# A transformer layer on eight cores: four of VectorE's weight units move from the key blocks to the value units in the ring's order

**Profile.** How to read it: one execution, slowest core, us unless ns; L and a number is a source line. 1 busy time by engine, 2 the same in 40 slices (tenths; PEclk the granted TensorE clock), 3 DMA queues, 4 the chain that set the end, 5 groups by cost and what they waited for, 6 DMA issues and landing times.

```text
span 1106.4 us, 11581 instructions; the slowest of 8 cores (1098.9 to 1106.4 us)
## 1 busy us (share of the span) xinstructions
PE 914.4 (83%) x4398; PEld 452.0 (41%) x4398; DVE 446.5 (40%) x790; ACT 200.6 (18%) x645; POOL 243.1 (22%) x327
## 2 busy tenths in 40 slices
PE   0489999899899999999999765764578776899976
PEld 0134444454344444445575212213335654445432
DVE  3720067554233210222442001565998777900000
ACT  4211112110000000321111002021117876100000
POOL 2000000000000000000000000018968998445520
PEclk9879999999999999999999998985889999689999
DMA  8999999999998999899979999989999999999995
GB/s 264 347 337 339 337 335 339 338 333 334 345 328 287 336 307 319 270 345 342 325 255 342 344 341 335 341 287 324 339 345 324 339 341 334 307 329 340 342 326 214
DMA packets 55527, 358.45 MB, mean 324 GB/s; under 512 B 8920, under 2 KB 9960, under 8 KB 15336
## 3 DMA queue, kind: packets, MB, share of 16 engines
q1 hardware_dynamic: 34416, 236.49, 63.1%
q0 software_dynamic: 18464, 115.97, 31.0%
q10 hardware_dynamic: 2592, 5.25, 1.4%
HBM read 375.44 MB, written 0.52 MB: 340 GB/s over the span
## 4 chain that ended last, share of the span: by engine, by line
PE 47%; DMA 24%; POOL 12%; DVE 9%; issue 6%; ACT 1%; SPq 1%; POOLq 0%; ACTq 0%; DVEq 0%
PE ps L1035 10%; PE ps L1165 8%; POOL slot L331 7%; PE ps L1123 6%; DMA slot<-peer_v,v_idx 5%; PE ps L1076 5%; DMA w<-ka 5%; DVE slot L988 4%; DMA w<-wo 4%; POOL slot_q L359 3%; DMA x_rest<-x_restT 2%; POOL slot_a L360 2%; PE ps L1292 2%; PE ps L1322 2%; DMA w<-wq 2%
## 5 line engine op out<-in xcount | busy, mean ns | idle before, releaser
L331 POOL DMA_INDIRECT slot<-peer_u,idx x64 | 67.1, 1049 | 756.4 <-DVE idx L899 733.5
L677 DVE SCALAR_TENSOR_TENSOR acc<-w,c,acc 128x2048 f32<-128x2048 f32 x56 | 131.6, 2350 | 138.0 <-DMA w<-fill 136.8
L988 DVE SCALAR_TENSOR_TENSOR slot<-slot,ps 128x1024 f32<-128x1024 f32 x128 | 151.2, 1217 | 26.9 <-PE ps L1446 26.4
L1455 PE MATMUL ps<-slot,wz 128*64 128x512 f32 x512 | 116.5, 610 | 10.4 <-DMA slot<-peer_v,v_idx 9.7
L1446 PE MATMUL ps<-h_parts,halves_r 128*128 128x512 f32 x256 | 96.7, 491 | 21.5 <-DVE slot L988 17.4
L1123 PE MATMUL ps<-x_kv,w 128*128 128x448 f32 x256 | 99.6, 548 | 8.7 <-DMA w<-ka 8.7
L1455 PEld LDWEIGHTS ps<-slot,wz 128*64 128x64 f32 x512 | 57.6, 224 | 68.7 <-issue 46.4
L1165 PE MATMUL ps<-w,x_kv 128*128 128x512 f32 x192 | 84.4, 596 | 0.0
L1035 PE MATMUL ps<-w,h_own 128*64 128x512 f32 (+1 forms) x384 | 83.8, 579 | 0.0
L331 POOL DMA_INDIRECT slot<-peer_v,v_idx x64 | 63.7, 995 | 65.1 <-PE ps L1455 37.1
L1123 PEld LDWEIGHTS ps<-x_kv,w 128*128 128x128 f32 x256 | 48.7, 192 | 59.2 <-issue 46.5
(11 more groups left out here) (294 smaller groups left out, 1069.2 us busy)
## 6 DMA issues: line engine op xcount, KB each, us to landing
w<-fill SPq DMA_DIRECT2D x56, 1024.0 KB, 14.3
w<-ada SPq DMA_DIRECT2D x32, 1024.0 KB, 21.0
w<-gate SPq DMA_DIRECT2D x32, 1024.0 KB, 11.7
w<-wo SPq DMA_DIRECT2D x16, 1024.0 KB, 22.5
w<-wq SPq DMA_DIRECT2D x16, 1024.0 KB, 21.5
w<-ka SPq DMA_DIRECT2D x8, 1024.0 KB, 15.1
w<-qa SPq DMA_DIRECT2D x8, 1024.0 KB, 15.1
w<-va SPq DMA_DIRECT2D x8, 1024.0 KB, 11.5
```

The source lines that it names most:

```text
L331: pool.indirect_dma_start(slot[n % SLOTS][:, :], None, a[src], bass.IndirectOffsetOnAxis(ap=rows, axis=0), bounds_check=last_row, oob_is_e ...
L677: dve.scalar_tensor_tensor(M.acc[:, section, :], M.w[:, PLACE[n]:PLACE[n] + SIZE["fill"]], M.c1[:, k:k + 1], M.acc[:, section, :], ALU.mul ...
L988: dve.scalar_tensor_tensor(rows, rows, 1.0, psf[:, 512 * b:512 * b + 1024], ALU.mult, ALU.mult, accum_out=M.dots[:, t, j:j + 1]).then_inc( ...
L1455: last = pe.matmul(ps[half(h), j, :], M.wz[:, :, TILES[n]], slot[(OWN + n) % SLOTS][:, at:at + 512], start=(n == 0), stop=(n == OWN - 1))
```

**Old kernel.**

- Median of three runs: 1120.54 us (1117.09 to 1209.88)
- Profiled execution: 1108.27 us
- Its span on the slowest core, core 2: 1106.4 us
- Spans of all cores: 1098.9 to 1106.4 us
- TensorE busy: 914.4 us, 83% of the span
- VectorE busy: 446.5 us, 40%
- Moved by DMA: 358.45 MB, mean 324 GB/s
- Share of TensorE and of DMA in the chain that ended last: 47% and 24%

**Computes.**

```python
def _layer(x, xc, c, c_ctx, lp, rope, update_ctx):
    mod = (jax.nn.silu(c) @ lp['w_ada'] + lp['b_ada'])[:, None, :]
    modc = jax.nn.silu(c_ctx) @ lp['w_ada'] + lp['b_ada']
    sh1, sc1, gt1, sh2, sc2, gt2 = jnp.split(mod, 6, axis=-1)
    shc1, scc1, gtc1, shc2, scc2, gtc2 = jnp.split(modc, 6, axis=-1)
    h = _modulate(_rms(x, lp['g_pre_mix']), sh1, sc1)
    hc = _modulate(_rms(xc, lp['g_pre_mix']), shc1, scc1)
    y, yc = _token_mixing(h, hc, lp, rope, update_ctx)
    x = x + gt1 * _rms(y, lp['g_post_mix'])
    h2 = _modulate(_rms(x, lp['g_pre_ffn']), sh2, sc2)
    x = x + gt2 * _rms(_peer(h2, lp), lp['g_post_ffn'])
...
def _token_mixing(h, hc, lp, rope, with_ctx_out):
    qa, ka, va, cq, ckv, kpe, ga, gb = _split_in(h @ lp['w_in'])
```

**Change tried.** Only the list `UNITS` changes. One `fill` unit fewer stands ahead of `kpe`, and one fewer ahead of each of `ka` 5, 6 and 7. One more stands ahead of `va` 1 and of `va` 3 (`2 + i % 2`), and two ahead of `va` 7, which had none of its own. The total stays 56, and from `va` 7 on the list is the same. Ring places and waits follow from the list.

```diff
@@ -71,17 +71,17 @@
-UNITS += fillers(3) + [("ckv", 6)] + fillers(3) + [("ckv", 7)] + fillers(4) + [("kpe", 0)]
+UNITS += fillers(3) + [("ckv", 6)] + fillers(3) + [("ckv", 7)] + fillers(3) + [("kpe", 0)]
 
 for i in range(5):
     UNITS += fillers(3) + [("ka", i)]
 UNITS += [("qa", 0), ("qa", 1)]
 for i in range(3):
-    UNITS += fillers(3) + [("ka", 5 + i), ("qa", 2 * i + 2), ("qa", 2 * i + 3)]
+    UNITS += fillers(2) + [("ka", 5 + i), ("qa", 2 * i + 2), ("qa", 2 * i + 3)]
 for i in range(4):
-    UNITS += fillers(2) + [("va", i), ("cq", 2 * i), ("cq", 2 * i + 1)]
+    UNITS += fillers(2 + i % 2) + [("va", i), ("cq", 2 * i), ("cq", 2 * i + 1)]
...
-UNITS += fillers(1) + [("va", 6), ("qb", 4), ("qb", 5), ("gate", 4), ("gate", 5)] + [("va", 7), ("gate", 6), ("gate", 7)]
+UNITS += fillers(1) + [("va", 6), ("qb", 4), ("qb", 5), ("gate", 4), ("gate", 5)] + fillers(2) + [("va", 7), ("gate", 6), ("gate", 7)]
```

**Effect.** Change in run time: -0.43%.

The changed kernel takes 1114.93 us (median of 13 runs, lowest 1110.12), the kernel before 1120.54 us (13 runs, lowest 1114.82). The ratio of the two is 0.9957, with a 95% interval of 0.9938 to 0.9977: 4.8 us less, between 2.6 and 6.9. The forecast was 9 us. The ratio leaves out disturbed executions, as all ratios here do, while the medians contain them; where too few others were left no ratio is given, and of a disturbed profile only the other cores are read.

The account below looks back on a forecast made before the run. Weight stream bounds the later key blocks, TensorE the value units. Gains of 8.6 us at `ka` 7 and 1.7 us of clock, less 1 us of value waits, gave 9.3 us; forecast 1111.5 us, range 1103 to 1121 us.

Parts of the forecast that it names:

- two tests that would prove me wrong: Wrong if value units wait over 4 us in sum, or the last `wo` comes earlier by less than 6 us.
- waits at `kpe`, `ka` 0 and `ka` 1: Start of the key stretch: `kpe` loses its whole 1.4 us wait, and `ka` 1 starts 3.1 us earlier.
- waits at `ka` 2 to 7: Later key blocks: waits of 0.3, 2.5 and 2.7 us at `ka` 5, 6 and 7 go; `ka` 7 starts 8.6 us earlier.
- full clock back at `ka` 6 and 7: `ka` 7, with no wait ahead, takes 12.3 us instead of 13.99, gaining 1.7 us.
- waits of the value units: Value stretch: 1 us taken off the gain for waits at `va` 3 and `va` 5.
- `ka` 1: the weights are there at 200.6 [...] 3.1 us earlier: At `ka` 1, weights land at 200.6 us with TensorE free at 199.1, so the block starts 3.1 us earlier.
- the working: Value units at 3.09 us a unit: margin 3.6 us at `va` 0, never below zero, 1.0 at `va` 3, 0.1 at `va` 5.
- the value units become the bound: Rival, value stretch: a dearer unit makes value units wait, leaving a gain of 3 to 6 us (1115 to 1119); chance 0.18.
- The rival's own sum for 3.4 us a unit: Value stretch at 3.4 us a unit: waits of some 7 us, gain 3 us, time 1117.5 us.
- the cores end closer together: Across cores: gains of 7 to 10 us on each slow core and 9 us on the slowest, so spans draw together.
- Covers: Two additions ahead of the queries' rotary step priced at nothing; their weights would have to come 13 us late to cost anything.
- The tail kept what it was given: After the value units, the tail's stream starts earlier with TensorE, so the gain is carried to the end.

Follow-up runs that it names:

- the first profile: First profiled execution of the changed kernel, no further edit: 1110.12 us, against 1108.27 us for the first profile of the kernel before.
- the pair from one chip: Kernel before and changed kernel, both run and profiled on a third chip with no further edit: ratio 0.9924, medians 1107.14 and 1098.59 us.
- third before: Third profile of the unchanged kernel before, taken on the third chip; profiled 1106.29 us, median there 1107.14 us.
- third after: Third profile of the changed kernel, no further edit, on the third chip; profiled 1098.96 us, ratio 0.9924 to the kernel before.
- the two first profiles: First profiled executions of the kernel before and of the changed kernel: 1108.27 and 1110.12 us.
- bias later: Changed kernel with attention bias and mask fetched after the fifth key block's copy and added together later: ratio 0.9916 to the kernel before, profiled 1099.10 us.

**Why the prediction came out as it did.**

*The direction and the mechanism held.* The key blocks were bound by the stream and the value units by TensorE, and four units moved from one to the other take the waits away. No profile of the changed kernel has waits over 0.2 us in the mean at `ka` 2 to 7, and the last two blocks take 24.6 us in place of 25.8 to 26.4.

*The size, recorded runs.* Gained: 4.8 us where 9 were forecast. I had named two tests that would prove me wrong. One was met in the first profile: the last `wo` came 2.8 us earlier and not 6 or more. The other, value units that wait for over 4 us, was not (3.7 us at most, core 7). On the pair from one chip the last `wo` is done 7.8 us earlier in the mean of the cores, and the ratio gives 8.4 us.

By terms, forecast on core 2, then the mean of the pair (third before, third after), then that of the two first profiles:

| term, us | forecast | pair | first profiles |
|---|---|---|---|
| waits at `kpe`, `ka` 0 and `ka` 1 | 3.1 | 2.4 | 0.4 |
| waits at `ka` 2 to 7 | 5.5 | 3.6 | 3.9 |
| full clock back at `ka` 6 and 7 | 1.7 | 1.8 | 1.2 |
| time of `ka` 1 itself | 0 | 0.4 | -1.2 |
| waits of the value units | -1 | -1.2 | -2.0 |
| sum | 9.3 | 7.0 | 2.3 |
| measured, `ckv` 7 to `va` 7 | | 7.5 | 2.5 |

*The step that failed* is "`ka` 1: the weights are there at 200.6 [...] 3.1 us earlier". In the first profile they were there at 202.3 us (185.65 + 16.63), 1.4 us earlier. Of the missing 1.7 us most fits the slower stream: `ckv` 7's weights landed 0.4 us later than before (162.4 us, 162.1), and from there to `ka` 1 the stream took 39.9 us, where 41.6 less one unit, 38.5, were to be expected; at 330 GB/s in place of 340 those 38.5 us become 39.7 (an estimate). In the pair the same weights landed 2.9 us earlier (198.0 us, 200.9, means of the cores), so the step held there. The wait there stayed at 3.2 us, and so the second error followed: I took the clock's loss to vanish with the waits at `ka` 6 and 7, but a wait was left at `ka` 1, and there the clock fell instead, for 1.2 us in the mean and 2.8 on core 2.

*The value units' waits* were mis-sized by the factor of two in the first profile (2.1 us for 1), and nearly right in the others (1.3 us). They stood at `va` 3 and `va` 5, where the working had margins of 1.0 and 0.1 us. It is the rival "the value units become the bound" in a small form: the price of a unit decided it. From the landing of `va` 0 to that of `va` 5 the stream brings 27 MB; it took 86.2 us in the first profile and 85.6 and 85.7 us in the others (means of the cores), so 3.19 and 3.17 us a MB in place of 3.09. By the working of the prediction 3.17 us give no margin at `va` 3 and a wait of 1.8 us at `va` 5 (an estimate), and 1 us was a guess between that and nothing. The rival's own sum for 3.4 us a unit is off: the same steps give 8 us of waits and a gain of 2 us, not 7 and 3.

*A core that isn't typical.* Core 2's waits at `ka` 5 to 7, 5.5 us, were the largest of the eight; the mean at `ka` 2 to 7 was 3.9. The forecast for the slowest core was made from that core, and after the change another is slowest. This makes the second line of the table 1.6 to 1.9 us too high wherever it is measured. Nor do the cores end closer together, as I had expected: their spans lay 7.5 us apart and now 7.6 in the first profiles, 7.0 and 6.8 in the pair.

*Covers.* The rotary step now starts at 424.63 us, 3.85 us earlier than in the earlier trace rows, with its two extra additions ahead of it, and TensorE takes its result at 444.28 us, 3.91 us earlier than in the earlier trace rows: nothing was lost there. The tail kept what it was given in every profile of the change, but for 0.7 us in the first: 226.4 to 227.4 us from `va` 7 to the last `wo`, before 226.6.

*What stays open.* That a slower memory costs the changed kernel more than the one before is the likely reason for 4.8 us in one measurement and 8.4 in another, since after the change more of the program runs at a full stream and less idle time is left to absorb it. It fits: where the first thirteen runs of each were made, the lowest time of the changed kernel was 11.7 us over its lowest on the third chip (1110.12 and 1098.38), that of the kernel before 8.6 (1114.82 and 1106.25). But no profile of the kernel before was taken at that bandwidth, so it is argued and not shown. The two intervals, 0.9938 to 0.9977 and 0.9909 to 0.9938, touch only at their ends.

**What to carry to other kernels.**

Before you take the time that one execution shows at a wait, compare a stretch in which the program doesn't change: here one execution moved some 1.5% less, visible from 20 us on, long ahead of the first moved transfer, and two profiles showed no gain where a pair from one chip shows 8 us. When transfers move from a stretch bound by the stream into one bound by an engine, keep a running margin at every use, work it out on several cores, and see what else shares the stream at the tightest place: 864 KB on another queue were worth a wait of 1 to 3 us. An idle DMA share is only free if the ring has space at that moment; ask which engine gives the place back, and what that engine waits for.

**What the hardware showed that I had not expected.**

**The clock falls behind waits, and the loss follows the wait that is left.** In the profiles of before, blocks of 14.0 us in place of 12.3 stood behind waits at `ka` 1, 6 or 7, on different cores in each execution, and in no block without a wait ahead. After the change, of these three only `ka` 1 has a wait, and only `ka` 1 took longer, up to 15.2 us. With that wait gone as well (bias later) all three take 12.2 to 12.3 us on every core. A wait of 3.2 us cost core 2 another 2.8 us in the block behind it, part of which ran at the lower level, 1.2 GHz (granted clock 0.96 from 163 to 244 us, where it had been 1.00); one of 3.2 us at the same place had cost it nothing before. So the loss isn't certain, but a wait removed is worth more than its length. The Trainium skill (TensorE: Matmul & The Clock Gate, section Part 1: The HAM clock gate) has the clock fall when the array was idle and come back when it is busy; the blocks agree, as none without a wait ahead fell.

**A full stream isn't one number.** At a DMA share of 0.99 to 1.00 the eight cores got 336 to 340 GB/s each in the mean of the stretches up to 244 us, and 332 to 334 in one execution, which then waited longer at `ka` 0, `ka` 1 and the value units, and took 0.7 to 1.0 us more from `va` 7 to the last `wo` than the other two profiles of the same kernel. The rate isn't the same along the program either: in the value stretch, 314 to 440 us, the three profiles of the change show 330 to 334 GB/s at a share of 0.99 (means of the cores). No run here shows why.
